# Stick-breaking attention of a hybrid decoder: queries and keys transposed by DMA, key sums split in two parts, shorter masks, and an opening with two tiles

**Profiler page.** The page is one execution under the profiler, slowest core; times in us unless marked ns, Lnnn a source line. Parts: engine busy times, 40 slices in busy tenths (PEclk is TensorE's granted clock), DMA queues, the critical chain, the costliest instruction groups (busy, mean ns, idle before and its releaser), DMA issues.

```text
span 2165.0 us, 27671 instructions
## 1 busy us (share of the span) xinstructions
PE 2159.6 (100%) x10061; PEld 1782.7 (82%) x10061; DVE 1244.6 (57%) x1615; ACT 1072.2 (50%) x1440; POOL 49.1 (2%) x29
## 2 busy tenths in 40 slices
PE   9999999999999999999999999999999999999999
PEld 8877888888888888888888888888888888888887
DVE  5764556555555555555667676765555555555555
ACT  6676446434443444444556676654444444444443
POOL 1100000000000000000010101000000000000000
PEclk9999999999999999999999999999999999999999
DMA  8784445666666665555576768656666666665553
GB/s 280 211 246 135 165 149 183 204 208 208 203 203 203 212 205 196 192 192 190 173 231 212 242 221 250 215 188 195 211 192 208 206 209 196 212 207 193 193 194 136
DMA packets 276388, 436.76 MB, mean 202 GB/s; under 512 B 109184, under 2 KB 111968, under 8 KB 265568
## 3 DMA queue, kind: packets, MB, share of 16 engines
q1 hardware_dynamic: 228032, 424.25, 59.8%
q10 hardware_dynamic: 47968, 11.58, 2.8%
q0 software_dynamic: 320, 0.02, 0.0%
HBM read 408.54 MB, written 2.10 MB: 190 GB/s over the span
## 4 chain that ended last, share of the span: by engine, by line
PE 99%; DVE 0%; ACT 0%; issue 0%; DVEq 0%; ACTq 0%
PE acc L1269 28%; PE acc L1271 28%; PE acc L1270 28%; PE work L1270 4%; PE work L1271 4%; PE work L1269 4%; PE work L1369 1%; PE work L1403 1%; PE work L1317 1%; PE work L1378 0%; PE acc L1258 0%; PE work L1410 0%; PE work L1380 0%; DVE x L1202 0%; PE work L1413 0%; DVE xT_lo L1056 0%
## 5 line engine op out<-in xcount | busy, mean ns | idle before, releaser
L831 ACT ACTIVATE w_hi<-raw 128x1024 fp32r<-128x1024 f32 x756 | 794.6, 1059 | 846.0 <-PE acc L1271 843.4
L1024 DVE TENSOR_TENSOR w_lo<-raw,w_hi 128x1024 fp32r<-128x1024 f32 x756 | 916.0, 1222 | 495.7 <-ACT w_hi L831 495.1
L1269 PE MATMUL acc<-w_hi,xT_hi 128*128 128x512 f32 (+1 forms) x2080 | 810.2, 390 | 0.7 <-DVE w_lo L1024 0.7
L1271 PE MATMUL acc<-w_hi,xT_lo 128*128 128x512 f32 (+1 forms) x2080 | 806.2, 388 | 0.0
L1270 PE MATMUL acc<-w_lo,xT_hi 128*128 128x512 f32 (+1 forms) x2080 | 806.0, 387 | 0.0
L1269 PEld LDWEIGHTS acc<-w_hi,xT_hi 128*128 128x128 f32 x2080 | 390.6, 188 | 83.6 <-DVE w_lo L1024 2.1
L1271 PEld LDWEIGHTS acc<-w_hi,xT_lo 128*128 128x128 f32 x2080 | 390.6, 188 | 80.4
L1270 PEld LDWEIGHTS acc<-w_lo,xT_hi 128*128 128x128 f32 x2080 | 390.7, 188 | 79.0
L1269 PE MATMUL work<-w_hi,stage_hi 128*128 128x512 f32 x352 | 137.0, 389 | 0.0
L1271 PE MATMUL acc<-w_hi,stage_lo 128*128 128x512 f32 x352 | 137.0, 389 | 0.0
L1270 PE MATMUL work<-w_lo,stage_hi 128*128 128x512 f32 x352 | 136.9, 389 | 0.0
(11 more groups left out here) (113 smaller groups left out, 1186.3 us busy)
## 6 DMA issues: line engine op xcount, KB each, us to landing
raw<-in_ffn_w_gate_dram SPq DMA_DIRECT2D x88, 1024.0 KB, 5.1
raw<-in_ffn_w_up_dram SPq DMA_DIRECT2D x88, 1024.0 KB, 5.1
raw<-in_ffn_w_down_dram SPq DMA_DIRECT2D x88, 1024.0 KB, 4.7
raw<-in_odd_w_in_dram SPq DMA_DIRECT2D x48, 1024.0 KB, 5.7
raw<-in_even_w_in_dram SPq DMA_DIRECT2D x33, 1024.0 KB, 5.7
raw<-in_even_w_out_dram SPq DMA_DIRECT2D x16, 1024.0 KB, 4.9
raw<-in_odd_w_out_dram SPq DMA_DIRECT2D x16, 1024.0 KB, 6.8
bias<-in_bias_dram SPq DMA_DIRECT2D x24, 384.0 KB, 4.1
```

The costliest lines, as they stand in the source:

```text
L831: act.activation(w_hi[:, s, :], raw[:, r // 2, (r % 2) * HALF:(r % 2 + 1) * HALF], ACT.Copy).then_inc(hi_ready, 1)
L1024: dve.tensor_tensor(w_lo[:, s, :], raw[:, r // 2, (r % 2) * HALF:(r % 2 + 1) * HALF], w_hi[:, s, :].bitcast(F32), ALU.subtract).then_inc(l ...
L1269: pe.matmul(out_ps, x_hi, wh, start=start, stop=False)
L1271: return pe.matmul(out_ps, x_lo, wh, start=False, stop=stop)
```

**Timings so far.**

| | before |
|---|---|
| time, median of three | 2167.43 us |
| the profiled execution | 2167.02 us |
| its span | 2165.0 us |
| TensorE busy | 2159.6 us (100%) |
| VectorE busy | 1244.6 us (57%) |
| ScalarE busy | 1072.2 us (50%) |
| share of TensorE in the chain that ended last | 99% |
| granted TensorE clock, mean of the core | 1.0 |
| one half of weights on ScalarE (w_hi) | 1059 ns |
| one half of weights on VectorE (w_lo) | 1222 ns |
| one weight load of TensorE | 188 ns |

**Task.**

```python
def stick_breaking_attention(q, k, v):
    # A[t,s] = sigmoid(z_ts) * prod_{s<j<t} (1 - sigmoid(z_tj)), s < t
    ...
        z = jnp.einsum('bhqd,bhkd->bhqk', qb, kt) * dh ** -0.5
        causal = key_pos[None, :] < q_pos[:, None]
        log_keep = jnp.where(causal, jax.nn.log_sigmoid(-z), 0.0)
        between = lax.cumsum(log_keep, axis=3, reverse=True) - log_keep
        w = jnp.where(causal, jnp.exp(jax.nn.log_sigmoid(z) + between), 0.0)
        return jnp.einsum('bhqk,bhkd->bhqd', w, vt)
```

**Change tried.** Four parts. (1) The queries and keys of the stick-breaking heads are no longer transposed on TensorE. VectorE splits their 32-bit words into two 16-bit planes, a DMA transposes the planes, ScalarE merges them. (2) The sums over the keys take the softplus terms as a rounded part and a rest, in two float32r products in place of one float32 product. (3) The two masks touch only the two blocks of three that they change, the later one in place in PSUM; the exponential then reads PSUM. (4) At the start, the first two tiles of the transposed x are made ahead of the first split of weights, the second chunk of weights is loaded in halves, and the filler products are 11 and 18 in place of 15 and 12.

```diff
+        TURNS_B = ((19, (28, 29), 30, q_nat, qT, NA // 2), (30, (34, 35), None, k_nat, kT, NA // 2),
+                   (41, (49, 50), 51, q_nat, qT, NA // 2 + PAIRS), (51, (54, 55), None, k_nat, kT, NA // 2 + PAIRS))
...
@@ steps_at
-        if t + 2 == k and kind == "soft":
-            later += [("words", qk, gone)]
+        if t + 2 == k:
+            later += [("words" if kind == "soft" else "rest", qk, gone)]
...
@@ walk, out_projection
-                        if k == 0 and kind == "stick":
-                            qkT(q_nat, qT, PLAIN_Q)
-                            qkT(k_nat, kT, PLAIN_K)
...
@@ walk
             e.begin()
+            e.first_tiles()
+            e.first_split(0)
             xT(0, 0)
-            e.first_split(0)
             e.first_split(1)
-            e.keep_busy(12)
+            e.keep_busy(18)
...
@@ layer0
+                for words, merges, scale, src, dst, scored in TURNS_B:
+                    if t in merges:
+                        e.nat_merge(dst, merges.index(t), scored - n.pair.c)
+                    if t == scale:
+                        e.nat_scale(HD ** -0.5)
+                    if t == words:
+                        nat_words(src, True)
                 if t == 38:
-                    qkT(q_nat, qT, PLAIN_Q)
-                    qkT(k_nat, kT, PLAIN_K)
                     evacuate(v_nat, 0)
...
@@ sync
+            in_halves(0, first_loaded, lambda: load_x(sp, 1))
             for k in range(1, KT // 4):
-                columns(even_w_in[0], slice(0, NB), [k])
+                if k == 1:
+                    in_halves(1, third_loaded)
+                else:
+                    columns(even_w_in[0], slice(0, NB), [k])
...
+                columns(even_w_in[0], slice(first, first + NB), after=after({**{t: turn_weights for t in TURN_A}, **{t: turn_nat for t in (15, 20, 25)}},
+                              [(k, 4 * i + k) for k in range(4)]))
+            out_projection(even_w_out[0], {1: turn_nat})
...
@@ scalar
+            def first_tiles():
+                act.wait_ge(xT_done, 1)
+                for kt in range(2):
+                    last = act.activation(xT_hi[:, kt, :], xT_banks(0, None)[0][:, kt * SEQ:(kt + 1) * SEQ],
+                                          ACT.Copy, scale=gains[:, kt:kt + 1])
+                last.then_inc(first_hi, 1)
...
+                if (what, kind) == ("rest", "stick"):
+                    if pair == NA // 2 + 1:
+                        act.wait_ge(big_loaded, 16 * len(BIG))
+                        act.activation(tri_r[:, :], c["tri"][:, :], ACT.Copy).then_inc(tri_made, 1)
+                    act.wait_ge(mid_ready, pair)
+                    act.activation(t_hi[:, :, :], t_buf[:, :, :], ACT.Copy).then_inc(thi_ready, 1)
                 if (what, kind) == ("mid", "stick"):
                     act.wait_ge(s_ready, pair)
-                    act.activation(p_buf[:, :, :], p_buf[:, :, :], ACT.Exp).then_inc(pt_ready, 1)
+                    act.activation(p_buf[:, :, :], score_banks(j, kind), ACT.Exp).then_inc(pt_ready, 1)
...
@@ vector
                 if (what, kind) == ("mid", "stick"):
...
-                    dve.tensor_tensor(p_buf[:, :, :], score_banks(j, kind), both(c["b_mask"][:, :]),
+                    dve.tensor_tensor(cut(score_banks(j, kind)), cut(score_banks(j, kind)), for_cut(c["b_mask"]),
                                       ALU.add).then_inc(s_ready, 1)
...
-                    dve.tensor_tensor(t_buf[:, :, :], t_buf[:, :, :], both(c["b_keep"][:, :]),
+                    dve.tensor_tensor(cut(t_buf[:, :, :]), cut(t_buf[:, :, :]), for_cut(c["b_keep"]),
                                       ALU.mult).then_inc(mid_ready, 1)
+
+                if (what, kind) == ("rest", "stick"):
+                    dve.wait_ge(thi_ready, pair - NA // 2)
+                    dve.tensor_tensor(t_lo[:, :, :], t_buf[:, :, :], t_hi[:, :, :].bitcast(F32), ALU.subtract).then_inc(tlo_ready, 1)
...
@@ tensor
                 if (what, kind) == ("mid", "stick"):
-                    pe.wait_ge(mid_ready, pair)
+                    pe.wait_ge(tri_made, 1)
+                    pe.wait_ge(tlo_ready, pair - NA // 2)
                     pe.wait_ge(oT_ready, n.pair.value(gone))
                     banks = score_banks(j, kind)
+                    for part in (t_hi, t_lo):
+                        for b in range(2):
+                            pe.matmul(banks[:, b, :], tri_r[:, :], part[:, b, :], start=False, stop=False,
+                                      skip_group_check=True)
                     for b in range(2):
-                        pe.matmul(banks[:, b, :], c["tri"][:, :], t_buf[:, b, :], start=False, stop=False,
-                                  skip_group_check=True)
                         last = pe.matmul(banks[:, b, P:SEQ], c["ones"][:, :], t_buf[:, b, SEQ:S384], start=False,
                                          stop=True, skip_group_check=True)
```

More of the change, by code:

```diff
@@ L33 @@
 NEG = -1e30
-PLAIN_Q, PLAIN_K = -1, -2
 S384 = 3 * P
@@ L238, in decoder_kernel @@
         t_buf = sb("t_buf", [P, 2, S384], F32)
-        p_words = sb("p_words", [P, 2, 2, 2, S384], U16)
+        with ExitStack() as s3:
+            p_words = sb("p_words", [P, 2, 2, 2, S384], U16, s3)
+        t_hi = sb("t_hi", [P, 2, S384], F32R)
+        t_lo = sb("t_lo", [P, 2, S384], F32R)
         p_wordsT = sb("p_wordsT", [P, 2, 2, 2, S384], U16)
@@ L244, in decoder_kernel @@
         t_two = sb("t_two", [P, 2, S384], F32)
+        tri_r = sb("tri_r", [P, P], F32R)
         n_wordsT = sb("n_wordsT", [P, 2, MT, 4, P], U16)
@@ L269, in decoder_kernel @@
         first_loaded = sem("first_loaded")
+        third_loaded = sem("third_loaded")
         zeros_made = sem("zeros_made")
@@ L285, in decoder_kernel @@
         xT_ready = sem("xT_ready")
+        first_hi = sem("first_hi")
+        first_lo = sem("first_lo")
         sumsq_ready = sem("sumsq_ready")
@@ L301, in decoder_kernel @@
         mid_ready = sem("mid_ready")
+        tri_made = sem("tri_made")
+        thi_ready = sem("thi_ready")
+        tlo_ready = sem("tlo_ready")
         o_done = sem("o_done")
@@ L346, in out_banks, with cut, for_cut @@
             return work_all[:, b0:b0 + 2, S384:NB]
-        def both(t):
-            return t.unsqueeze(1).broadcast_to([P, 2, S384])
+        def cut(t):
+            return t.rearrange("p h (b k) -> p h b k", k=P)[:, :, 0:3:2, :]
+        def for_cut(t):
+            return t[:, 0:P].unsqueeze(1).unsqueeze(1).broadcast_to([P, 2, 2, P])
         def load_x(eng, j):
@@ L393, in attend, with nat_words @@
                     n.pair.c += sum(v is not None for v in slots[1])
-            def nat_words(src):
-                e.nat_words(src)
+            def nat_words(src, plain=False):
+                e.nat_words(src, plain)
                 n.turn.c += 1
@@ L417, in attend_c, with needed @@
                     if t == 20:
-                        e.nat_scale()
+                        e.nat_scale(qk_gain[:, 2:3])
                     if t == 23:
                         e.nat_merge(kT, 0, 4 * (g + 1))
+            def needed(x0, k):
+                return (first_lo, 1) if x0 + k == 0 else (xT_ready, x0 + k // 2 + 1)
             def block(acc_set, src=(xT_hi, xT_lo), extra=None, first=False, added=None):
@@ L425, in block @@
                     half(src=src, kts=(2 * k, 2 * k + 1), acc_set=acc_set, start=k == 0, stop=k == 7,
-                         needs=(xT_ready, x0 + k // 2 + 1) if first else None, added=added)
+                         needs=needed(x0, k) if first else None, added=added)
                     if extra:
@@ L645, in decoder_kernel, with __init__ @@
         class Steps:
-            def __init__(self, begin=nothing, keep_busy=nothing, first_split=nothing, half=nothing, evacuate=nothing,
+            def __init__(self, begin=nothing, first_tiles=nothing, keep_busy=nothing, first_split=nothing, half=nothing, evacuate=nothing,
                          evacuate_kv=nothing, xT=nothing, norm_a=nothing, norm_b=nothing, qkT=nothing,
@@ L654, in __init__ @@
                 self.n, self.begin, self.keep_busy, self.first_split = None, begin, keep_busy, first_split
+                self.first_tiles = first_tiles
                 self.half, self.evacuate, self.evacuate_kv, self.xT = half, evacuate, evacuate_kv, xT
@@ L745, in _, with in_halves @@
             first = even_w_in[0].rearrange("(c t p) n -> c p t n", t=2, p=P)
[L746 to L750, removed]
+            def in_halves(k, loaded, after_first=None):
+                for h in range(2):
+                    sp.dma_start(raw[:, k, h * HALF:(h + 1) * HALF].rearrange("p (t n) -> p t n", t=2),
+                                 first[2 * k + h][:, :, 0:NB]).then_inc(loaded if h == 0 else raw_loaded[k], 16)
+                    if h == 0 and after_first:
+                        after_first()
+                n.chunk.c += 1
+            in_halves(0, first_loaded, lambda: load_x(sp, 1))
```

(56 more changed lines are left out.)

**Forecast.** The prediction took TensorE's queue to bound the kernel: 2167.4 - 4.5 (sums) - 3.3 (transposes) - 0.8 (opening) + 2 (returning waits) = 2160.8 us, range 2158.0 to 2164.2.

**Outcome.** About level: a run takes 0.31% less time than it did.

The changed kernel takes 2160.37 us (median of eight runs, 2160.06 to 2160.75); the kernel before, over the same rounds, 2166.96 us (2166.49 to 2167.81). The ratio is 0.9969, with a 95% interval of 0.9961 to 0.9978: 6.6 us less, between 0.2% and 0.4%.

A forecast was written before the change was run, and what follows sets the result against it.

The forecast's parts named there:

- TensorE bounds the kernel: Stretch with the stick-breaking pairs: TensorE's queue has no gap; work added to other engines costs only where TensorE waits for it.
- The sums: Sums over keys, each stick-breaking pair: four split-type products replace two float32 ones, saving 0.52 to 0.60 us, about 4.5 us over eight.
- The transposes: Queries and keys of the stick-breaking heads: transposes leave TensorE's queue; two take 1.66 us, four save 3.3 us.
- The opening: Kernel start: with two tiles ahead of the first weight split, the first product may start about 0.8 us sooner than 12.58.
- The waits that come back: Ahead of the pairs' sums: where ScalarE also merges or evacuates, sums come 0.4 and 1.9 us late; 2 us taken.
- the term at the first pair: First stick-breaking pair: its sums come 0.4 us late because ScalarE also merges planes or evacuates there.

**Why the prediction was nearly right, and where two of its terms were off.**

The main cause of the 6.6 us is that work left TensorE's queue where that queue had no gap. Single runs show it: with the sums over the keys in float32 again, alone, the kernel takes 2163.84 us in place of 2160.37, and a pair's sums 1.82 us in place of 1.24; with the transposes on TensorE again, alone, it takes 2161.66 us. In both the other engines were spared work, and the one wait that the change had given TensorE, 1.39 us ahead of the fourth pair's sums, went; the kernel was slower all the same.

**TensorE bounds the kernel, so what leaves its queue counts and what others take up does not, except for waits.** It held. VectorE and ScalarE took up 8.0 and 13.2 us of busy time, and TensorE waited for them once in the stretch with the stick-breaking pairs.

**The sums: 4.5 us were forecast.** 0.59 us a pair, 4.7 us over eight pairs by the traces. The estimate by width, 0.17 us for a product of 384 columns in float32r (the split type) from 0.23 us for 512, was right: two take 0.35 us from start to start. Two such products in place of one of float32, 0.64 us, are cheaper since the float32 one costs as much as 3.7 of them. The Trainium skill, "FP8 and Floating Point Precision", section "TensorE Precision Notes", says that true float32 takes four passes through the array; the 3.7 is close to that, with a float32r product taken as one pass.

**The transposes: 3.3 us were forecast.** 1.78 us for each two, 3.6 us in all, by the distance of the work around them. The forecast took the transposes by themselves, 1.66 us, and left out the slower start of the stream of weights behind them: its second product started 0.32 us after its first, where 0.23 us is usual.

**The opening: 0.8 us was forecast, and this step failed.** In the two profiles the first product starts at 12.58 and 12.62 us. The prediction named the fillers and the second transposes as what still stood ahead of the product, but did not add up their time; the 0.8 us was what it expected from low weights that are ready sooner. In the changed kernel the low weights are ready at 10.89 us (9.66 + 1.23), 1.7 us before the product: the wait for them is gone, and TensorE's own queue has taken its place, with six more fillers ahead of the second transposes. With 12 fillers there in place of 18 the kernel takes 2159.29 us, 1.1 us less; their row is 1.34 us shorter, and the product starts at 10.38 us (0.7 us of this because the first fillers were quicker in that execution). With the old opening put back alone it takes 2160.87 us, so the opening as built is worth about 0.4 us, which the runs do not tell from nothing. The profile of the changed kernel is also a late one: in five profiles with this opening and 18 fillers the product starts at 11.78 to 12.62 us, 12.31 on average. Only the earliest of them brings the 0.8 us.

**The waits that come back: 2 us were forecast, 0.4 at the first pair and 1.9 at the fourth.** At the fourth TensorE waited 1.39 us, for the reason named: ScalarE merges planes there. With the rounding copy of this one pair moved ahead of the second merge, the listed wait was gone and the kernel took 2159.29 us, 1.1 us less. By distance the delay is somewhat larger: from the third pair's sums to the fourth's it was 12.75 us, and 11.20 us with the transposes back on TensorE, where no merges stand. At the first pair there was no wait: the rest was ready 0.2 us before TensorE came (182.98 + 0.95 = 183.93 against 184.13), since ScalarE copied the queries out of PSUM (178.40 to 179.65) while VectorE still made its two passes (178.53 to 180.21). Nor was there one at the pairs between, at 1.3 us (193.21 against 194.53) and 0.6 us (205.16 against 205.72) of slack. So the slack was thin, as forecast, but it held, and the term at the first pair was nothing.

**The total.** The forecast gain, 6.6 us, is the measured one; the 0.4 us between 2160.8 and 2160.37 us is the kernel before, which took 2167.43 us when the forecast was made and 2166.96 us in these rounds. That the gain comes out so closely is partly luck. In the profiled pair the opening brought 0.8 us less than forecast, and the last stores ended 0.7 us later after the last additions (4.79 against 4.12 us), for which the prediction had no term; the waits cost 0.6 us less, and the sums and transposes brought 0.2 and 0.3 us more.

**The shorter masks** were given no term of their own. With them undone alone the kernel takes 2160.93 us, 0.6 us more, which the 95% intervals do not tell from nothing. In the trace the one wait grows from 1.39 to 1.67 us, by 0.3 us, the length by which one mask step is longer (0.96 against 0.69 us).

**What to carry to other kernels.**

Where one engine's queue has no gap, price a change by the distance between the starts of the work around it, before and after, and not by the durations of the rows, which overlap. When work moves to engines that have time on average, look at the one step where their pieces meet: here the sums of the fourth pair came 1.4 us late because a merge of planes, which nothing needed yet, stood in ScalarE's order ahead of the rounding copy that TensorE needed next. A wait taken away at an opening is worth nothing until everything else ahead of the same product has been timed too, one's own fillers first.

**What the runs showed of the hardware that was not expected.**

The first row of fillers does not take the same time in each execution: the same 11 fillers took 4.34 to 5.07 us over six profiles of kernels with this opening, 0.39 to 0.46 us each, and the first product of the stream started between 11.78 and 12.62 us in the five of them with 18 fillers behind. Those 18 took 4.18 us, 0.23 us each. The granted clock reads 1.00 in these stretches all the same, so what sets the pace of the first fillers is left open.

From the start of the last pair of additions to the end of the span, the stores took 4.12 us in the kernel before and 4.13 us with the transposes back on TensorE, but 4.79 us in the changed kernel and 4.42 to 4.89 us in the other runs with the DMA transposes of these heads. In the changed kernel the issue of the last store took 0.69 us, in the kernel before 0.33. In the profiled executions this difference of 0.66 us is most of what was missing with the transposes put back on TensorE: that kernel is 1.3 us behind the changed one at the end of the span, where 2.1 us had been expected, and 1.96 us behind at the start of the last pair of additions. Why the stores end later was not tried.
